# The first mixer for tile 0 alone ahead of the first gather, and tile 1's mixer beside it

## What was changed

- Heads, output gate, norm and output projection of the first mixer run for tile 0 alone ahead of the search; what tile 1 needs of it (`kept`) stays in SBUF. The output gate's four parts for tile 1 stand behind the keys and behind tile 0's output projection.
- Tile 1's heads (`second_heads`) come behind tile 0's queries on TensorE and ScalarE; VectorE's steps of them stand between its steps of the search and its rows. Tile 1's output projection, norm and queries follow.
- The search of tile 0 is in quarters (two heads, 32 gathers each); VectorE's rows begin behind the second quarter.
- The first 14 loads of weights use six slots, of which three lie in the row buffers; the first 12 gathers wait until those are read.

```diff
+        early_slot = {"a_gate": 0, "a_q": 1, "a_k": 2, "a_v0": 3, "a_v1": 4, "a_og0": 5, "a_og1": 0, "keys0": 4, "a_out0": 1,
+                      "a_out1": 2, "peer_q0_0": 3, "peer_q0_1": 5, "peer_q0_2": 4, "peer_q0_3": 5}
...
+            if n < len(early_slot):
+                slot_no.append(early_slot[key])
+            elif not last_gather:
+                slot_no.append((n - len(early_slot)) % RING)
...
-                        mul(b[:, 0:T], sh, NM, True, True).then_inc(bank_ready(f"w{h}"), 1)
-                        output_gate(GATE_PIECES[i][0])
+                        mul(b[:, 0:P], sel[:, h * P:(h + 1) * P], NM[:, 0:P], True, True).then_inc(bank_ready(f"w{h}"), 1)
+                        output_gate_part(0, i // 4, i % 4)
...
                 pe_keys(PE, "0")
+                for part in range(4):
+                    output_gate_part(1, 0, part)
                 pe_turn(PE, "yt", Y, "y_ready", tiles=(0,))
...
+        def second_heads(kept):
+            def on_tensor():
+                for i in range(MH + 1):
+                    if i < MH:
...
+                        mul(b[:, 0:P], sh, NM[:, P:T], True, True)
+                        mul(b[:, P:T], sh, NM[:, P:T], True, False)
+                        mul(b[:, P:T], ident, con("mask_s"), False, True).then_inc(bank_ready(f"w{h}"), 1)
...
+                        for j in range(2):
+                            last = mul(b[:, j * P:(j + 1) * P], KT[r, hp, j * P:(j + 1) * P], QT1[r, hp, :], True, True)
...
+            def head_step(i):
+                if i < MH:
+                    h = i
+                    V.wait_ge(bank_ready(f"s{h}"), turn(f"s{h}"))
+                    V.wait_ge(bank_free(f"w{h}"), turn(f"w{h}"))
+                    if h >= 2:
+                        V.wait_ge(bank_ready(f"n{h - 2}"), turn(f"n{h - 2}"))
+                    V.scalar_tensor_tensor(PT[h % 2][:, :], result(f"s{h}")[:, 0:T], MQK ** -0.5, WT[h % 2][:, :], ALU.mult, ALU.mult).then_inc(bank_free(f"s{h}"), 1)
+                if i >= 1:
+                    h = i - 1
+                    V.wait_ge(bank_free(f"n{h}"), turn(f"n{h}"))
+                    V.bn_stats(BST[:, h % 2, :], y1(h)).then_inc(*tick("dve_step"))
+                    V.wait_ge(*now("dve_step"))
+                    V.bn_aggr(MV1[:, h, :], BST[:, h % 2, :]).then_inc(*tick("dve_step"))
+            def on_vector(first):
+                for i in range(first, MH + 1):
+                    gather_some(1)
+                    head_step(i)
...
+                V.tensor_tensor(Y[:, 1, :], Y[:, 1, :], OG1[:, :], ALU.mult).then_inc(*tick("second_ready"))
...
-                    if table == "u":
-                        pool.wait_ge(picks_ready, 2 * (TT * l + tt) + 1)
                     for c in range(PICKS):
-                        if table == "u" and c == PICKS // 2:
-                            pool.wait_ge(picks_ready, 2 * (TT * l + tt) + 2)
+                        if table == "u" and c % (PICKS // pieces_of(n)) == 0:
+                            pool.wait_ge(picks_ready, picked(n) + c // (PICKS // pieces_of(n)) + 1)
+                        if n == 0 and c in (0, 4, 8):
+                            pool.wait_ge(*released[place[("peer_q0_0", "peer_q0_2", "peer_q0_3")[c // 4]]])
                         issue(n, c)
+        def pieces_of(n):
+            return 4 if n == 0 else 2
...
                 for g in range(4):
-                    if g == 2 and early:
-                        pick_half(tt, 0)
-                        dve_residual_half(1, 1)
-                        dve_first_norm(1)
...
                     best8(score, TV, TI, 0, lists)
+                    if early and g == 2:
+                        second_head_step(0)
...
+                    if early and g == 3:
+                        second_head_step(2)
+                    best8(lambda k: SC[:, k % 4, :], TV, TI, 8, lists)
+                    if early and g >= 2:
+                        second_head_step(2 * g - 3)
+                    if early:
+                        pick_piece(tt, g, (lambda: second_head_step(4)) if g == 3 else None)
+                    if early and g == 1:
                         V.wait_ge(*nth("x_copied", 2))
                         gather_begin(0)
...
                     pe_vector("g00", "a_ln0g")
                     pe_vector("b00", "a_ln0b")
-                    second_out(0)
+                    for part in range(4):
+                        output_gate_part(1, 1, part)
...
-                        second_out(1)
                 for tt in tiles[1:]:
+                    second_on_tensor()
+                    pe.wait_ge(*nth("second_ready", 1))
+                    pe_turn(PE, "yt", Y, None, tiles=(1,))
+                    for cb in range(2):
+                        pe_rows(PE, slot_of(f"a_out{cb}"), f"o{cb}1", XT, 1, 0, 512)
+                        weight_read(f"a_out{cb}", f"o{cb}1")
...
                     dve_first_norm(0)
-                    dve_residual_half(1, 0)
                 gather_some(10)
                 picks(tiles[0])
+                if l == 0:
+                    second_on_vector(5)
+                    gather_some(11)
+                    dve_residual_half(1, 0)
+                    gather_some(3)
+                    dve_residual_half(1, 1)
+                    dve_first_norm(1)
+                    gather_some(max(0, rows_left() - 10))
```

## What the kernel has to compute

```python
# mixer: proj = x @ w_in; causal over tokens, so tile 1 (tokens 128..255) reads keys and values of both tiles
qk = einsum('bhtd,bhsd->bhts', q, k) * w            # w = exp(log_w - m_t), causal
h = num / maximum(abs(den), exp(-m_t))              # per head, then layer norm of each head
out = (sigmoid(og) * hn) @ w_out
x = layer_norm(DN_ALPHA * x + mix, g, b)
# PEER, 8 heads, top 16 of 128 x 128 product keys, 16384 experts
s1, i1 = top_k(s[:, :, 0], 16); s2, i2 = top_k(s[:, :, 1], 16)
top_s, top_pos = top_k(s1 + s2, 16); gates = softmax(top_s)
act = gelu(einsum('thkd,td->thk', u[expert_idx], xt))
out = einsum('thk,thkd->td', gates * act, v[expert_idx])
```

## Baseline

| | before |
|---|---|
| time, median of 3 | 2207.68 us (2207.19 to 2208.1) |
| profiled execution | 2205.33 us, its span 2203.6 us |
| PE busy | 1516.9 us (69%) |
| DVE busy | 1454.3 us (66%) |
| POOL busy | 985.9 us (45%) |
| gathers | 147,456 packets, 536.94 MB, 62.2% of 16 engines |
| weights and the rest | 120,986 packets, 223.64 MB, 28.5% of 16 engines |
| HBM read | 757.88 MB |

### Its profile

The page is one execution under the profiler, slowest core; times in us unless marked ns, Lnnn a source line. Parts: engine busy times, 40 slices in busy tenths (PEclk is TensorE's granted clock), DMA queues, the critical chain, the costliest instruction groups (busy, mean ns, idle before and its releaser), DMA issues. The chain is left out here.

```text
span 2203.6 us, 17175 instructions
## 1 busy us (share of the span) xinstructions
PE 1516.9 (69%) x5302; PEld 872.0 (40%) x5302; DVE 1454.3 (66%) x3162; ACT 325.3 (15%) x776; POOL 985.9 (45%) x1059
## 2 busy tenths in 40 slices
PE   8988600477756469866763887565767556999997
PEld 7447600233334236323532543263433232566453
DVE  1237899788788855888787578877977666253101
ACT  1220100111111111111211111012310000223101
POOL 0102477677755555776456467643455452000000
PEclk9989855799776679987776999777568878999998
DMA  8436999999999999999999999999999999773771
GB/s 266 86 116 234 400 408 410 398 409 404 390 403 397 404 405 383 407 409 395 400 403 404 399 398 401 382 399 389 344 342 400 399 398 399 274 259 123 260 274 57
DMA packets 268532, 761.67 MB, mean 346 GB/s; under 512 B 21310, under 2 KB 46605, under 8 KB 267802
## 3 DMA queue, kind: packets, MB, share of 16 engines
q0 software_dynamic: 147456, 536.94, 62.2%
q1 hardware_dynamic: 120986, 223.64, 28.5%
HBM read 757.88 MB, written 2.62 MB: 345 GB/s over the span
## 5 line engine op out<-in xcount | busy, mean ns | idle before, releaser
L942 POOL DMA_INDIRECT ROWS<-in_peer_u,IDX x512 | 482.8, 943 | 439.1 <-DVE ROWS L987 297.6
L987 DVE SCALAR_TENSOR_TENSOR ROWS<-ROWS,XP 128x1024 f32<-128x1024 f32 x512 | 607.5, 1216 | 52.5 <-DMA ROWS<-in_peer_u,IDX 44.6
L942 POOL DMA_INDIRECT ROWS<-in_peer_v,IDX x512 | 488.7, 954 | 310.6 <-DVE XP L991 113.7
L991 DVE SCALAR_TENSOR_TENSOR XP<-ROWS,GATE,XP 128x1024 f32<-128x1024 f32 x316 | 406.1, 1285 | 195.4 <-DMA ROWS<-in_peer_v,IDX 192.0
L288 PE MATMUL bank<-ring,XT 128*128 128x512 f32 (+6 forms) x928 | 394.5, 582 | 58.7 <-DMA ring<-in_ffn_w_up 31.1
L288 PE MATMUL bank<-ROWS,DG 128*128 128x512 f32 x774 | 372.3, 638 | 87.7 <-DMA ROWS<-in_peer_v,IDX 82.3
L288 PEld LDWEIGHTS bank<-ring,XT 128*128 128x128 f32 x928 | 184.7, 209 | 248.0 <-issue 177.9
L288 PEld LDWEIGHTS bank<-ROWS,DG 128*128 128x128 f32 x774 | 154.6, 205 | 298.4 <-issue 180.6
L288 PE MATMUL bank<-XT,ring 128*128 128x128 f32 (+2 forms) x1504 | 202.4, 300 | 35.8 <-DMA ring<-in_w_in 17.7
L288 PEld LDWEIGHTS bank<-XT,ring 128*128 128x128 f32 (+1 forms) x1504 | 194.6, 203 | 47.7 <-DMA ring<-in_w_in 18.5
L387 POOL TENSOR_TENSOR stat<-stat,CN 128x1 f32<-128x1 f32 x6 | 3.3, 548 | 325.6 <-DVE stat L1867 130.4
(11 more groups left out here) (388 smaller groups left out, 1468.9 us busy)
## 6 DMA issues: line engine op xcount, KB each, us to landing
ring<-in_peer_w_q SPq DMA_DIRECT2D x16, 2048.0 KB, 19.0
ring<-in_ple_w_gate SPq DMA_DIRECT2D x10, 2048.0 KB, 19.4
ring<-in_ffn_w_gate SPq DMA_DIRECT2D x8, 2048.0 KB, 19.0
ring<-in_ffn_w_up SPq DMA_DIRECT2D x7, 2048.0 KB, 19.3
ring<-in_a_w_in SPq DMA_DIRECT2D x6, 2048.0 KB, 9.7
ring<-in_w_in SPq DMA_DIRECT2D x6, 2048.0 KB, 23.8
ring<-in_ffn_w_down SPq DMA_DIRECT2D x6, 2048.0 KB, 30.1
ROWS<-in_peer_u,IDX POOLq DMA_INDIRECT x512, 12.7
```

The source lines that it names most:

```text
L942: G.indirect_dma_start(ROWBUF[slot(n, c)][:, :], None, tables[table], bass.IndirectOffsetOnAxis(IDX[:, tt, c:c + 1], axis=0)).then_inc(row ...
L987: V.scalar_tensor_tensor(row, row, 1.0, XP[:, :], ALU.mult, ALU.mult, accum_out=ACTV[:, tt, c:c + 1]).then_inc(row_used, 1)
L991: V.scalar_tensor_tensor(XP[:, :], row, gate, XP[:, :], ALU.mult, ALU.add).then_inc(row_used, 1)
```

## Measured

The edit cost 0.83% of the run time.

The changed kernel takes 2225.31 us (median), the kernel before 2206.88 us in the same runs: ratio 1.0083, 95% interval 1.0071 to 1.0095, so 18.4 us slower. One execution of the changed kernel took 4708.82 us; the ratio rests on the fast ones. The profiled execution took 2223.73 us, its span 2222.0 us.

A forecast was written before the change was run, and what follows sets the result against it. TensorE was taken to bound the kernel before the first gather, the DMA engines behind it; the gather starts about 36 us earlier, but only one to three MB of lead, 3 to 8 us, remain: 2202 us, range 2186 to 2216.

The forecast's parts named there:

- The pace of a head, about 3.1 us: On TensorE ahead of the gather: a head with one tile and one gate piece takes about 3.1 us instead of 6.06.
- The first search near 155 us: Ahead of the gather: eight heads give back some 23 us, gate columns take about 4; search starts near 155, not 174.97.
- VectorE has nearly no slack behind the gather, and the DMA engines starve: Behind the gather: a row costs VectorE 1.15 us against DMA's 1.25; from 185 to 298 us 31 MB move where 45 could.
- Tile 1's chain 13 us, its norm 7, waits 9 for the output projection: VectorE between its rows: 13 us for tile 1's chain, 7 for its norm, another 9 waiting for the output projection.
- Query weights that wait for slots let the DMA engines starve: Behind the gather: tile 1's query weights wait for output projection slots until about 298 us, so can't fill the DMA engines.
- From 298 us on the DMA engines are full: After about 298 us: with a lead of one to three MB left, 3 to 8 us, the DMA engines are full again.
- The rival: slower if the chain stalls VectorE for 25 us, 2217 us: Behind the gather: tile 1's chain stalls VectorE 25 us instead of 9, DMA engines idle, about 2217 us; slower had chance 0.23.

## Afterwards

### Why the prediction missed

It forecast 2202 us, 2186 to 2216, with faster likeliest; the kernel takes 2225.31 us and is 18.4 us slower than before. The main cause of the measured outcome: what the change takes from in front of the first gather it pays for behind it, between 206 and 300 us, where the DMA engines move 246 GB/s instead of 401. Two limits meet there. VectorE sets the pace of the rows, as tile 1's chain (the steps of its eight heads) stands between them: with the chain left out, 28.93 MB of rows move in that stretch instead of 23.13, and the kernel takes 2203.81 us, 21.5 less. And no weights fill the gap, where 12.7 MB moved before, as their slots are held for tile 1; they load behind 300 us, and VectorE then waits 19.2 us for rows. (This second limit is read from the traces; no run frees all the slots.) Eight heads give back 23 us on TensorE (6.06 to 3.16 us a head), so the trade about breaks even; and a new wait came on top, for the load of the keys that the search needs: loaded earlier, they bring 11.6 us (2213.75 us), of which 9.0 show in the trace at the end of the first pass.

- **The pace of a head, about 3.1 us.** Right: 3.16 us.
- **The first search near 155 us.** This step failed. It came at 165.4 us. The forecast took the output gate's columns behind the keys for the only thing that could hold tile 0, and put no wait for the keys themselves. They landed as late before (36.1 us from issue, 34.7 after); the heads hid it, and the change took 23 us of heads away. TensorE waits 10.92 us, and half of what the heads gave is gone. With the keys early the first search came at 156.8 us and the first row at 188.1, near the forecast's 155 and 185. By 206 us the changed kernel leads by 9 MB (42.0 against 33.0), where the forecast had 13.
- **VectorE has nearly no slack behind the gather, and the DMA engines starve.** The mechanism was right, its size was not. The forecast had 31 MB from 185 to 298 us, 274 GB/s; the trace shows 246 GB/s from 206 to 300 us, and 261 with the keys early. By 300 us the kernel with the keys early has moved 68.3 MB against 70.7 before, where the forecast had a lead of one to three MB left.
- **Tile 1's chain 13 us, its norm 7, waits 9 for the output projection.** The chain's work was sized about right, its price was not: without it VectorE is busy for 10 us less in the first pass (183.99 us instead of 194.05), but the pass is 17.0 us shorter and the kernel 21.5 us faster. Its own waits are 6.9 us, on TensorE and ScalarE between dependent steps; the forecast had none of those. The wait for the output projection was 2.6 us instead of 9. TensorE's clock had indeed fallen: the granted clock is 0.50, its lower level of 1.2 GHz, from 206 to 300 us, and TensorE had no work from 206 to 232 us. The Trainium skill, page "TensorE: Matmul & The Clock Gate", section "Part 1: The HAM clock gate", has 1.2 GHz for an idle array and 2.4 GHz for a busy one; the trace agrees, as its stretches without TensorE work read 0.50 and its dense ones 1.00.
- **Query weights that wait for slots let the DMA engines starve.** True of the stretch: 12.7 of the 14.6 MB that it lacks are weights. What that costs in time was measured only for two loads of 2.1 MB. With the output projection's two slots freed behind tile 0 the kernel took 2218.98 us, 6.3 us less (2.6 us by the bytes), and the DMA engines stood idle later instead, 253 GB/s from 320 to 340 us with VectorE busy for 19.90 of 20 us.
- **From 298 us on the DMA engines are full.** Nearly right: 400 GB/s from 300 to 420 us, 409 before, which is 1 MB less.
- **The rival: slower if the chain stalls VectorE for 25 us, 2217 us.** The kernel did get slower, but not for this reason: stalls of the chain and of the output projection are 9.5 us in all.

Of the 23 us between forecast and time the keys are 11.6. The other 12 lie behind the first gather. There VectorE's first pass lasts 37 us longer than before: the chain's work is 10 us of that, one more quarter of the search and tile 1's norm, both now between the rows, about 10 more, and the rest is waits, for rows above all. No run took these apart further.

### What to carry to other kernels

Work moved out of one engine's stretch into another's is gained only if the engine that sets the pace there has room for it: price it as busy time plus the waits between its dependent steps on that engine, not as the share that DMA leaves idle. Ask too what else can fill the DMA engines meanwhile: before the change weights did, and behind it their slots were held. When a change shortens a stretch, look through what was in flight beneath it: a load that nobody waited for may have been hidden by the very work that goes. And a count of bytes moved by a certain time, from the rates of a few stretches, tells within 2 us here what a DMA-bound kernel will lose at its end.

### What the runs showed of the hardware

A store of 1.5 MB of bias rows to DRAM, whose source lies on eight partitions, slows the loads that are under way with it, as far as these runs show (none leaves the store out). The keys (1 MB) took 34.7 us to land behind it and 12.0 us when they were loaded well ahead of it. With the keys loaded early, the output projection's weights, which then follow the store directly, took 37.0 us to land; they took 23.4 us in the changed kernel. The rates in 40 slices of 1.75 us between 60 and 130 us in the changed kernel's DMA view, in which the store, the keys and the first of these weights are under way, stay near 50 GB/s in most slices from 79 to 109 us:

```profile
GB/s 0 0 0 0 0 0 0 0 0 0 4 54 52 50 50 82 182 190 52 52 50 50 53 60 51 52 52 56 131 228 370 393 387 391 384 385 391 383 389 390
```

And loads of weights take a large share of the DMA engines from the rows. The timeline of VectorE in the changed kernel, behind tile 1's norm, when it has only rows to use:

```profile
344.83 1.22 DVE L1110 SCALAR_TENSOR_TENSOR ROWS<-ROWS,XP 128x1024 f32<-128x1024 f32 x1 [0.84 <-DMA ROWS<-in_peer_u,IDX]
...
346.89 1.22 DVE L1110 SCALAR_TENSOR_TENSOR ROWS<-ROWS,XP 128x1024 f32<-128x1024 f32 x1 [0.83 <-DMA ROWS<-in_peer_u,IDX]
```

A row comes every 2.06 us while weights load, against 1.28 us when rows are alone (405.03, 406.31 and 407.59 us are the starts of three rows there).
